# A hybrid decoder layer on eight cores: weights multiplied as fp32 words instead of as two halves

## The edit

- The halves are gone: no `whi`, no `wlo`, no operand is cut. All multiplications by weights are plain fp32. The slots for raw pieces go from 6 to 17, and TensorE frees a slot itself, when it has read the piece.
- A job on the own tokens uses four column tiles: tile j holds the 32 tokens and takes 256 of the 1,024 output columns, and writes partitions 32j to 32j+31 of one bank. The pieces of these jobs (WIDE) are one row block of 128 by 1,024 columns.
- Gates (exp, ln, exp), the norms of q and of the branch outputs and the merge are applied in that bank's layout (128 partitions by 256 columns). `stage`, `own_copy`, `fold` and `fold_add` are gone; a result is turned by two transposes only where the next multiplication needs it by channel.
- A job on all tokens (TALL) multiplies once, in fp32, with 128 stationary columns.
- q and k of the sparse attention are kept as fp32 (one multiplication where two were), rope and finish are on VectorE, and the order of the stream and of all steps is new; the loads of tables and of mem are on the queue of the weights.

```diff
-RAW_SLOTS, SPLIT_SLOTS, STAGES = 6, 6, 2
+RAW_SLOTS = 17
-    gg*8 gq*1 kv0*1 gq*1 kv0*1 gq*1 kv0*1 gq*1 kv0*1 kv1*4 nq*8 gk*4 kv2*4 mgm*8 small*1 cmp0*4 ng*8 cmp1*4
-    mga*8 gv*8 mq*8 mgb*2 mk0*1 mgb*2 mk0*1 mgb*2 mk0*1 mgb*2 mk0*1 zba0*2 mk1*1 zba0*2 mk1*1 zba0*2 mk1*1
-    zba0*2 mk1*1 mg*8 zba1*8 mv*8 zm0*4 zm1*4 out*8
+    gg*8 kv0*1 ng*2 kv0*1 ng*2 kv0*1 ng*2 kv0*1 ng*2 small*1 gk*1 gq*1 nq*1 gk*1 gq*1 nq*1 gk*1 gq*1 nq*1 gk*1 gq*1
+    nq*1 kv1*1 nq*1 kv1*1 nq*1 kv1*1 nq*1 kv1*1 nq*1 kv2*1 mga*2 kv2*1 mga*2 kv2*1 mga*2 kv2*1 mga*2 cmp0*4 cmp1*4
+    mq*8 mk0*1 mg*2 mk0*1 mg*2 mk0*1 mg*2 mk0*1 mg*2 mk1*1 mgb*2 mk1*1 mgb*2 mk1*1 mgb*2 mk1*1 mgb*2 gv*8 mgm*8 za*8
+    zb*8 mv*8 zm*8 out*8
...
         raw = sb("raw", [P, RAW_SLOTS, 2 * NCOL])
-        whi = sb("whi", [P, SPLIT_SLOTS, 2 * NCOL], F32R)
-        wlo = sb("wlo", [P, SPLIT_SLOTS, 2 * NCOL], F32R)
...
                 if tick >= RAW_SLOTS:
-                    old = tick - RAW_SLOTS
-                    sp.wait_ge(hi_made(old).sem, hi_made(old).of(old))
-                    sp.wait_ge(lo_made(old).sem, lo_made(old).of(old))
+                    sp.wait_ge(piece_done.sem, piece_done.of(tick - RAW_SLOTS))
...
             def piece(tick):
...
-                    elif job in OWN:
...
-                        pe.matmul(o, st, hi[:, d, :], start=start, stop=False, skip_group_check=True)
-                        ins = pe.matmul(o, st, lo[:, d, :], start=False, stop=stop, skip_group_check=True)
+                if job in WIDE:
+                    for j in range(4):
+                        if job in ("gv", "mv"):
+                            st = px["a" if job == "gv" else "m"][:, s, j * TO:(j + 1) * TO]
+                        else:
+                            st = (yt[job[1]] if job[0] == "z" else acct if job == "out" else xo)[:, s, :]
+                        ins = pe.matmul(own_bank(job)[j * TO:(j + 1) * TO, 0:OC], st, w[:, j * OC:(j + 1) * OC],
+                                        start=first, stop=last, skip_group_check=True)
...
-                            pe.matmul(o, hi[:, d, c], xth[:, k, :], start=start and m % 2 == 0, stop=False,
-                                      skip_group_check=True)
-                            pe.matmul(o, hi[:, d, c], xtl[:, k, :], start=False, stop=False, skip_group_check=True)
-                            ins = pe.matmul(o, lo[:, d, c], xth[:, k, :], start=False, stop=stop,
-                                            skip_group_check=True)
+                            ins = pe.matmul(o, w[:, d, m * P:(m + 1) * P], xt[:, 2 * s + d, :],
+                                            start=first and d == 0 and m % 2 == 0, stop=last and d == 1,
+                                            skip_group_check=True)
...
             def gate_exp(job):
                 act.wait_ge(piece_done.sem, job_end(job))
+                dst = merge[MERGES[job]] if job in MERGES else own[GATES[job]]
+                settled(f(dst[:, :], own_bank(job)[:, 0:OC], ACT.Exp, scale=-1.0))
+                sigmoid_of_exp(dst[:, :]).then_inc(gate_exp_done.sem, 1)
```

More of the change, by code:

```diff
@@ L134 @@
[L134 to L138, removed]
@@ L275, in layer @@
+        yt = {c: sb(f"yt_{c}", [P, KB, TO]) for c in "abm"}
+        acct = sb("acct", [P, KB, TO])
+        share_b = sb("share_b", [P, 2, 16, NKV * NP_])
+        px = {c: share_b[:, n, :, :].rearrange("p c n -> p (c n)").rearrange("p (k n) -> p k n", k=KB)
+              for n, c in enumerate("am")}
+        blocks = share_b
         xtok = sb("xtok", [P, NT, D])
+        memx = sb("memx", [P, NT, D])
         share_c = sb("share_c", [P, 2048])
         ct = share_c[:, :].rearrange("p (b g s) -> p b g s", b=2, g=NKV)
-        memx = share_c[:, :].rearrange("p (t n) -> p t n", t=NT)
@@ new lines, in layer @@
+        scratch = share_l[:, :]
+        loga = sb("loga", [P, NT, GH * DK])
+        share_d = sb("share_d", [P, 2 * GH * LEVELS * TO])
+        logt = share_d[:, 0:NT * GH * DK].rearrange("p (t n) -> p t n", t=NT)
+        lvk, lvq = (share_d[:, n:n + GH * LEVELS * TO].rearrange("p (h l s) -> p h l s", h=GH, l=LEVELS)
+                    for n in (0, GH * LEVELS * TO))
+        vs = sb("vs", [P, 2, NT, NKV * HD])
+        squares = sb("squares", [P, 2, OC])
+        rope_a, rope_b = sb("rope_a", [P, 2, OC]), sb("rope_b", [P, 2, OC])
@@ L304, in layer @@
+        rdup = sb("rdup", [P, 2, 2 * OC])
+        oa, obt = (rope_a[:, n, :].rearrange("p (g d) -> p g d", g=NKV) for n in range(2))
+        odup = rdup[:, 0, :].rearrange("p (g c d) -> p g c d", g=NKV, c=2)
+        kt = sb("kt", [HD, 2, NKV, SEQ])
+        qt = sb("qt", [HD, NKV, GROUP, TO])
+        kct = sb("kct", [HD, NKV * NP_])
+        ssk, rsk = sb("ssk", [P, 7, NKV]), sb("rsk", [P, 7, NKV])
         gexp = sb("gexp", [P, GH, NSUM])
+        share_m = sb("share_m", [P, NT * NSUM])
+        sums = share_m[:, :].rearrange("p (t n) -> p t n", t=NT)
@@ L335, in layer @@
         smax, nbias = sb("smax", [P, 2, 2]), sb("nbias", [P, 2, 2])
         csm, csc = sb("csm", [P, NKV]), sb("csc", [P, NKV, NP_])
-        share_v = sb("share_v", [P, P])
-        cpt, vec = share_v[0:NKV * NP_, :], share_v[0:54, :]
+        mmax, msum = sb("mmax", [P, 1]), sb("msum", [P, 1])
+        asum, oweight = sb("asum", [P, NKV, 3]), sb("oweight", [P, NKV, 3])
+        gates = sb("gates", [P, NKV, 3])
+        own = {c: sb(f"own_{c}", [P, OC]) for c in "abm"}
+        merge = {c: sb(f"merge_{c}", [P, OC]) for c in "abm"}
@@ new lines, in layer @@
+        yown = {c: sb(f"yown_{c}", [P, OC]) for c in "am"}
+        acc, macc = sb("acc", [P, OC]), sb("macc", [P, OC])
+        mqs, rkm = sb("mqs", [P, OC]), sb("rkm", [P, MEM])
+        oscr, outs = sb("oscr", [P, OC]), mqs
+        gss, grs, qss, qrs = (sb(n, [P, 1]) for n in ("gss", "grs", "qss", "qrs"))
+        own_bt = sb("own_bt", [P, KB, TO])
+        mqt = sb("mqt", [P, MH, 2, TO])
+        xot, xon = sb("xot", [P, KB, TO]), acc[:, :].rearrange("p (k s) -> p k s", k=KB)
+        xrs = sb("xrs", [P, TO])
@@ L339, in layer @@
+        result = sb("result", [P, KB, TO])
+        cstage = sb("cstage", [P, P])
+        hid = sb("hid", [P, 2, 2, NKV * NP_])
+        w2 = sb("w2", [P, 2, 2, HD])
+        share_v = sb("share_v", [NKV * NP_, P])
+        vec, cpt = share_v[0:54, :], share_v
         vbd = sb("vbd", [NKV * NP_, NKV, HD])
-        oa, obt = (share_s[:, n:n + 256].rearrange("p (g d) -> p g d", g=NKV) for n in (0, 256))
-        odup = share_p[:, 1, :].rearrange("p (g c d) -> p g c d", g=NKV, c=2)
-        mmax, msum = sb("mmax", [P, 1]), sb("msum", [P, 1])
@@ new lines, in layer @@
+        gate_exp_done = signal("act", "gate_exp")
+        mem_rstd_done = signal("act", "mem_rstd")
+        mk_copy_done, mk_square_done, mk_rstd_done = (signal("act", s) for s in ("mk_copy", "mk_square", "mk_rstd"))
+        mq_rstd_done, go_rstd_done = signal("act", "mq_rstd"), signal("act", "go_rstd")
+        ym_out_done, acc_out_done = signal("act", "ym_out"), signal("act", "acc_out")
+        out_copy_done = signal("act", "out_copy")
+        x_norm_done, angles_done, masks_copy_done = (signal("dve", s) for s in ("x_norm", "angles", "masks_copy"))
@@ L438, in layer @@
+        sum_done, rope_done, finish_done = (Signal(sem(f"{s}_done"), keys_of("dve", k)) for s, k in
+                                            (("sum", "rope"), ("rope", "rope"), ("finish", "finish")))
+        kc_low_done = signal("dve", "k_low")
+        gate_out_done, ng_out_done = signal("dve", "gate_out"), signal("dve", "ng_out")
+        gq_low_done, gk_own_done = signal("dve", "gq_low"), signal("dve", "gk_own")
         alpha_min_done, log_decay_done, past_k_done = (signal("dve", s) for s in ("alpha_min", "log_decay", "past_k"))
@@ L566, in split_width, with tall_bank, bank_readers @@
-        def split_width(tick):
-            return KB * SMALL if TICKS[tick][0] == "small" else 2 * NCOL
+        def own_bank(job):
+            return ps[:, 2 + OWN_ORDER.index(job) % 2, :]
+        def tall_bank(t):
+            return ps[:, t, :]
+        def bank_readers(job):
+            if job in GATES:
+                return [(gate_out_done, (job,))]
+            if job in MERGES:
+                return [(gate_exp_done, (job,))]
+            if job[:2] == "kv":
+                return [(rope_done, ("kv", int(job[2]), t)) for t in range(NT)]
+            if job[:2] == "mk":
+                return [(mk_copy_done, (int(job[2]),)), (mk_low_done, (int(job[2]),))]
+            if job[0] == "z":
+                return [(mix_done, (job[1],))]
+            return {"gk": [(gk_out_done, ()), (gk_low_done, ())], "small": [(lr_out_done, ()), (gates_exp_done, ())],
+                    "nq": [(rope_done, ("q", 0, 0))], "mq": [(mq_scale_done, ())], "gq": [(gq_out_done, ())],
+                    "gv": [(go_out_done, ())], "mv": [(mo_out_done, ())], "out": [(out_copy_done, ())],
+                    "cmp0": [(cmp_out_done, (0,))], "cmp1": [(cmp_out_done, (1,))]}[job]
```

(197 more changed lines are left out.)

1277 lines of the change are left out of this document (426 added, 851 removed).

## What the kernel has to compute

```python
def hybrid_layer(x, mem, positions, ...):
    xn = rms_norm(x, norm_gain)
    proj = xn @ w_in                                  # (256, 1024) @ (1024, 11840)
    (gla_q, gla_k, gla_v, gla_lr, gla_gate, nsa_q, nsa_kv, nsa_g, nsa_gate,
     mem_q, mem_gate, merge) = jnp.split(proj, ...)
    # a: gated linear attention, from gla_q, gla_k, gla_v and a decay from gla_lr
    y_a = rms_norm(gla_chunked(q, k, v, log_a), gla_out_norm) * silu(gla_gate)
    # b: sparse attention over compressed, selected and window keys; norms and rotary on q and k
    y_b = nsa_attention(...) * silu(nsa_gate)
    # m: attention over 256 memory tokens
    mkv = rms_norm(mem, mem_norm_gain) @ w_mem_kv
    y_m = memory_attention(mq, mk, mv) * silu(mem_gate)
    z = einsum('bscw,cwd->bscd', [y_a, y_b, y_m], w_branch)
    return x + (sum(sigmoid(merge) * z)) @ w_out
```

## Where the time went without the edit

| | |
|---|---|
| time, median of 3 runs | 367.6 us (364.5 to 370.73) |
| span of the profiled execution, slowest core | 367.1 us (cores: 358.3 to 367.1) |
| mean granted TensorE clock of the dies | 0.899 and 0.903 |
| busy: TensorE, VectorE, ScalarE, GpSimd | 288.1, 314.0, 190.4, 225.6 us |
| DMA | 81.89 MB, mean 223 GB/s |
| chain that ended last | TensorE 34%, VectorE 33%, issue 18%, DMA 10% |

### Its profile

One profiled execution on the slowest core, in us unless ns is written; L12 is line 12 of the kernel. 1 busy time (PEld: TensorE's weight loads), 2 busy tenths in 40 slices (PEclk: granted clock), 3 DMA queues, 4 the chain that ended last, 5 costly groups with the idle time before them and its releaser, 6 DMA issues.

```text
span 367.1 us, 4630 instructions; the slowest of 8 cores (358.3 to 367.1 us)
## 1 busy us (share of the span) xinstructions
PE 288.1 (78%) x1457; PEld 230.0 (63%) x1457; DVE 314.0 (86%) x314; ACT 190.4 (52%) x292; POOL 225.6 (61%) x112
## 2 busy tenths in 40 slices
PE   1557999649996799897889788859699597775955
PEld 0344787438875496667668567749499466653443
DVE  2689777999699979999969897998989988878792
ACT  3384666543436254764744573645455475725640
POOL 4189509999958925786825466725576386752530
PEclk9988999987999588898969899889999978968889
DMA  7997999896664587669784759959779988677920
GB/s 165 229 304 198 286 291 307 241 259 181 205 162 116 166 238 239 203 181 303 213 252 157 225 123 282 293 178 257 256 221 265 300 234 291 222 227 249 297 93 14
DMA packets 47898, 81.89 MB, mean 223 GB/s; under 512 B 6555, under 2 KB 11506, under 8 KB 47875
## 3 DMA queue, kind: packets, MB, share of 16 engines
q1 hardware_dynamic: 47331, 80.09, 73.7%
q10 hardware_dynamic: 544, 1.51, 1.4%
HBM read 81.46 MB, written 0.13 MB: 222 GB/s over the span
## 4 chain that ended last, share of the span: by engine, by line
PE 34%; DVE 33%; issue 18%; DMA 10%; SPq 2%; ACT 2%; DVEq 0%; ACTq 0%
DVE wlo L1358 12%; DMA raw<-in_w_in 10%; DVE whi L1352 7%; PE ps L713 6%; PE ps L714 6%; PE ps L701 4%; PE ps L719 3%; PE ps L721 3%; PE ps L722 3%; PE ps L1012 2%; DVE kgo L1436 2%; PE ps L659 1%; PE ps L966 1%; DVE ps L1680 1%; ACT whi L1054 1%
## 5 line engine op out<-in xcount | busy, mean ns | idle before, releaser
L1760 POOL TENSOR_TENSOR wlo<-raw,whi 128x1024 fp32r<-128x1024 f32 (+1 forms) x58 | 160.1, 2768 | 118.4 <-ACT whi L1054 81.0
L1358 DVE TENSOR_TENSOR wlo<-raw,whi 128x1024 fp32r<-128x1024 f32 x91 | 161.5, 1793 | 14.4 <-ACT whi L1054 10.9
L1054 ACT CAST whi<-raw 128x1024 fp32r<-128x1024 f32 x111 | 115.0, 1047 | 72.3 <-DMA raw<-in_w_in 30.4
L713 PE MATMUL ps<-whi,xo 128*128 128x512 f32 (+1 forms) x160 | 73.7, 461 | 23.3 <-POOL wlo L1760 13.4
L714 PE MATMUL ps<-wlo,xo 128*128 128x512 f32 (+1 forms) x160 | 70.1, 438 | 0.0
L1352 DVE CAST whi<-raw 128x1024 fp32r<-128x1024 f32 (+1 forms) x38 | 50.9, 1345 | 10.9 <-DMA raw<-in_w_in 6.9
L713 PEld LDWEIGHTS ps<-whi,xo 128*128 128x128 f32 x160 | 35.8, 223 | 36.2 <-issue 28.0
L714 PEld LDWEIGHTS ps<-wlo,xo 128*128 128x128 f32 x160 | 35.5, 222 | 6.8 <-issue 0.5
L713 PE MATMUL ps<-whi,share_y 128*128 128x256 f32 (+2 forms) x80 | 30.6, 395 | 3.5 <-DVE share_y L1644 2.8
L719 PE MATMUL ps<-xth,whi 128*128 128x256 f32 x96 | 30.1, 314 | 3.4 <-DVE share_s L1369 3.4
L714 PE MATMUL ps<-wlo,share_y 128*128 128x256 f32 (+2 forms) x80 | 29.7, 383 | 0.0
(11 more groups left out here) (260 smaller groups left out, 478.9 us busy)
## 6 DMA issues: line engine op xcount, KB each, us to landing
raw<-in_w_in SPq DMA_DIRECT2D x92, 512.0 KB, 6.0
raw<-in_w_branch SPq DMA_DIRECT2D x24, 512.0 KB, 5.3
raw<-in_w_mem_kv SPq DMA_DIRECT2D x16, 512.0 KB, 5.3
raw<-in_w_out SPq DMA_DIRECT2D x8, 512.0 KB, 4.7
raw<-in_w_cmp_k SPq DMA_DIRECT2D x4, 512.0 KB, 4.1
raw<-in_w_cmp_v SPq DMA_DIRECT2D x4, 512.0 KB, 4.6
xtok<-in_x SPq DMA_DIRECT2D x2, 512.0 KB, 8.9
share_c<-in_mem ACTq DMA_DIRECT2D x1, 1024.0 KB, 10.0
```

Of the source, the lines that this page charges most:

```text
L713: pe.matmul(o, st, hi[:, d, :], start=start, stop=False, skip_group_check=True)
L1054: act.copy(hi_piece(tick), raw_piece(tick)).then_inc(hi_made_act.sem, 1)
L1358: tt(lo_piece(tick), raw_piece(tick), hi_piece(tick).bitcast(F32), ALU.subtract).then_inc(lo_made_dve.sem, 1)
L1760: tt(lo_piece(tick), raw_piece(tick), hi_piece(tick).bitcast(F32), ALU.subtract).then_inc(lo_made_pool.sem, 1)
```

## On the chip

Change in run time: -14.6%.

| | time, median | ratio to before |
|---|---|---|
| before | 368.24 us (364.5 to 370.73, 6 runs) | |
| changed | 312.99 us (310.62 to 313.76, 6 runs) | 0.854, 95% interval 0.846 to 0.862 |

The kernel is 15% faster.

What follows compares the result with a forecast made beforehand. The prediction took VectorE to bound the kernel before, and TensorE, then the transfers, to bound the changed one: 215 us, then 67 us and an 8 us tail, 290 us. It predicted 292 us, between 277 and 318.

Steps and rivals of the forecast that it cites:

- What bound the kernel before: Weights on their way to TensorE: VectorE was tightest, busy 37.3 of 40 us in a middle stretch, with 212 us on halves.
- the two-part sum: Whole stream: 215 us for the first 93 of 149 pieces, then 67 us for 39 pieces and an 8 us tail.
- the first part: First 93 of 149 pieces: TensorE needs about 215 us with start and waits, more than their transfer of 165 us.
- the second: After the first 93 pieces, with 17 slots full: 39 pieces of 1.72 us follow, 67 us, and a tail of 8 us.
- the term of 100 + 35 + 55 = 190 us: TensorE's work for the first 93 pieces, including all pieces on all tokens (100 us) and nearly all attention.
- the pieces on all tokens: 24 pieces on 2,048 columns each: up to 4.3 us apiece on TensorE, 100 us together.
- The wide pieces: 112 own-token pieces on four column tiles running side by side: 0.55 us for a piece of four, 62 us together.
- The way to the other side: Column tiles run one after another in long streams: 2.2 us a wide piece, about 400 us; chance of slower 0.03.
- the transfers alone: Whole kernel: 81.89 MB at 305 GB/s take 268 us, plus a 12 us start.
- TensorE alone: Whole kernel: about 220 us of work, including an estimated 60 us for attention, transposes and small jobs.

## Afterwards

### Why the prediction was right in its sum, and what it missed

**What bound the kernel before** was said to be VectorE, with 212 us of work on the halves into which every piece of the weights was cut. Making the halves is the main cause of the measured outcome: with the low halves no longer made, and everything else in the old kernel left as it was, the time fell from 367.27 to 300.79 us. That run takes 161.5 us of subtractions from VectorE and 160.1 from GpSimd at once, so that it was VectorE rather than GpSimd rests on the chain that ended last (33% VectorE, none on GpSimd) and not on a run. The changed kernel, at 302.71 and 312.99 us in two sets of runs, is no faster than the old one without its low halves. The new form of TensorE's work is what lets it do without halves and still multiply in full; it brought no time beyond them.

**TensorE takes over, then the transfers.** The prediction split the stream in two: 215 us, set by TensorE, up to the end of the first 93 of 149 pieces, and 75 us, set by the transfers, behind it; 290 us. In the trace the first piece behind them begins at 204.2 us on core 0 and at 230.7 us on core 7, and 81 and 78 us follow. So the two-part sum was right in form. For the die at full clock the total was right too (core 0 ended at 285.2 us, die 0 at a median of 290.2 us), with some luck: there the first part was put 11 us too high and the second 6 us too low. That the first part is TensorE's was shown by leaving half of the multiplications on all tokens out, which took the time to 287.74 us. That the slots join the parts was shown by six slots for raw pieces instead of 17, which took 326.36 us.

**The step that missed is the term of 100 + 35 + 55 = 190 us of TensorE's work in the first part, taken as one number for all cores.** It stands for the pieces on all tokens, the pieces on the own tokens, and the rest. The first part from 12 us on, for core 0 and then for core 7 (us; busy us of TensorE, its weight loads, VectorE, ScalarE and GpSimd; granted clock, DMA share, GB/s):

```profile
12.00:204.20 192.20, 179.05 (x1315) 111.35 (x1319) 50.06 (x115) 47.27 (x115) 19.39 (x20) 0.97 0.91 289
12.00:230.70 218.70, 205.61 (x1315) 124.82 (x1319) 50.29 (x115) 47.51 (x115) 19.39 (x20) 0.84 0.83 258
```

TensorE was busy for 179.1 us on core 0 and for 205.6 us on core 7, with the same instructions and with the 13 us of waits that had been put down. The difference is the granted clock: 179.1 us at 0.97 are 207 us at 0.84. Of the three terms, the pieces on all tokens took 90.3 us on core 0 and 105.5 us on core 7. TensorE was busy without a pause on both between 60 and 80 us, and there the clocks had already parted, 1.00 and 0.84. The slowest of eight cores is the metric, so 309 us and not 285 was the end. The rates that the sum was built on came from 4 and 8 multiplications in a kernel in which VectorE kept TensorE waiting; nothing in its trace showed eight cores with plain fp32 multiplications back to back. With one operand of the pieces on all tokens made zero the clock between 100 and 140 us was back at 0.96 to 1.00 on all cores, and the time went from 302.71 to 294.93 us, 3 us from the 292 that were predicted. So of the 21 us between 292 and 313 the clock is the one cause that the runs show: 17 us lie between the medians of the two dies of one execution (307.6 and 290.2), which run the same program. The predicted range, 277 to 318 us, holds 312.99, but no bound of it was worked out for a lower clock; in that respect it is luck.

In "TensorE: Matmul & The Clock Gate", Part 1, the Trainium skill describes a peak-current limit that takes a whole die to 13/16 of its clock once three of its cores run dense multiplications, and that all-zero operands don't trip. By that rule an eight-core kernel is to be costed at 0.81, and the predicted 190 us would have become 235 us and the whole about 335 us (an estimate from the page's figure and the prediction's terms). The traces agree with it in part. From 60 to 200 us the rows of die 1 stand at 0.76 to 0.84, and with zeros in one operand of the pieces on all tokens the loss was gone. They also show that such a stretch doesn't always meet it: the four cores of the other die, about as busy with the same program in the same execution, stood at 0.96 to 1.00 between 60 and 140 us.

**The wide pieces**, the 112 pieces on the own tokens with four column tiles each, were put at 0.55 us each, 62 us together. They took 82 us on core 7 and 79 us on core 0. In a burst the price holds: two pieces, 16 records, are done in 1.05 us:

```profile
230.71 1.05 PE L595 MATMUL ps<-raw,share_b 128*32 128x256 f32 x16
```

Most of the rest was spent in the last 80 us: 45.5 us on core 7 for 56 of them, at a mean clock of 0.70, while TensorE waited for transfers anyway. There the error cost little.

**The way to the other side**, tiles that run one after another, was priced at about 400 us. With three of every four wide pieces forced into one tile the kernel took 350.66 us. The mechanism was real and its price too high: a piece in one tile cost about 1.8 us (an estimate from 168.7 us for all 112 pieces) and not 2.2, and in the last third such pieces made 36 us more of busy time but the stretch only 16 us longer, since the rest hid behind the transfers.

### What to carry to other kernels

When an engine that prepares operands bounds the kernel, the cheapest proof is to stop preparing and keep everything else: it gives the size of the prize before the rewrite. When the work of two resources isn't spread evenly over the stream, add up the stretches, each with its own bound, and join them by what the buffer can hold; here the transfers alone gave 280 us and TensorE alone about 220, against 302.71 and 312.99 measured. And cost TensorE's stretch at the clock of the worst die, not at that of the trace in which TensorE still had to wait.

### What the runs showed of the hardware

- The same program ran at two speeds on the two dies of one execution: between 100 and 140 us a granted clock of 1.00 on die 0 and 0.79 to 0.81 on die 1. In other executions the slow cores were not a whole die: in one, cores 0, 1, 6 and 7 had 0.79 to 0.80 over the run and the four between them 0.87 to 0.89. In the later set of runs one die had 0.87 to 0.88 in that window; with zeros in one operand of the pieces on all tokens every core was back at 0.96 to 1.00, and 7.8 us went.
- Two other kernels lost less. The kernel before without its low halves, with fp32r multiplications on all 128 columns and TensorE busy for 88% of the span, had 0.94 to 0.99 over the run on all cores, and the changed kernel with most wide pieces in one column tile had 0.97 to 0.99. Why is open. The changed kernel as it is was not run in one set with these two, so the chip isn't ruled out as a reason.
- With TensorE fed without gaps its own work got cheaper: the same multiplications took 261.8 us of busy time instead of 288.1, with the granted clock at 0.95 instead of 0.88.
- A plain fp32 multiplication of 512 columns on the full array cost 0.95 us on core 0 at full clock (45.8 us for 48). In the last pieces of the kernel before, fp32r multiplications of 512 columns followed each other every 0.23 us. The Trainium skill gives four passes for true fp32 in "FP8 and Floating Point Precision", TensorE Precision Notes; the trace agrees, as 0.95 is about four times 0.23.
